# Cutting the weight remainder of the memory pass, the attention passes and the gate unit into one piece instead of four on GpSimd

**Profile.** One profiled execution on the slowest core, in us unless ns is written; L12 is line 12 of the kernel. 1 busy time (PEld: TensorE's weight loads), 2 busy tenths in 40 slices (PEclk: granted clock), 3 DMA queues, 4 the chain that ended last, 5 costly groups with the idle time before them and its releaser, 6 DMA issues.

```text
span 3064.5 us, 52140 instructions
## 1 busy us (share of the span) xinstructions
PE 3034.0 (99%) x20520; PEld 3007.1 (98%) x20520; DVE 1120.4 (37%) x1999; ACT 1121.5 (37%) x1459; POOL 2113.7 (69%) x1321
## 2 busy tenths in 40 slices
PE   9999999999999999999999999999999999999998
PEld 8999999999999999999999999999999999999997
DVE  7844334434422567755611020215222222122213
ACT  6333333333333425435333333334333333333333
POOL 9876666666666857645866666667666666666665
PEclk9999999999999999999999999999999999999999
DMA  7555554555555663323454554545554445444453
GB/s 236 181 152 171 171 168 152 170 171 171 169 170 163 193 220 123 106 76 99 134 156 151 152 150 147 150 144 152 152 151 148 147 150 151 148 147 150 151 150 117
DMA packets 243460, 471.90 MB, mean 154 GB/s; under 512 B 14801, under 2 KB 35857, under 8 KB 241297
## 3 DMA queue, kind: packets, MB, share of 16 engines
q1 hardware_dynamic: 240752, 455.66, 48.6%
q10 hardware_dynamic: 2592, 14.62, 1.3%
HBM read 451.28 MB, written 18.94 MB: 153 GB/s over the span
## 4 chain that ended last, share of the span: by engine, by line
PE 94%; DVE 2%; POOL 2%; ACT 1%; DMA 1%; issue 0%; SPq 0%; POOLq 0%; DVEq 0%; ACTq 0%
PE banks L486 28%; PE banks L488 28%; PE banks L487 27%; POOL wlo L446 2%; PE banks L510 2%; PE banks L512 2%; PE banks L511 2%; PE banks L1405 1%; PE banks L1430 1%; PE banks L524 0%; PE banks L525 0%; PE banks L526 0%; PE banks L1358 0%; PE banks L1346 0%; PE banks L1279 0%; PE banks L1421 0%
## 5 line engine op out<-in xcount | busy, mean ns | idle before, releaser
L446 POOL TENSOR_TENSOR wlo<-raw,whi 128x1024 fp32r<-128x1024 f32 (+4 forms) x1278 | 2080.7, 1647 | 925.4 <-ACT whi L438 924.9
L438 ACT ACTIVATE whi<-raw 128x1024 fp32r<-128x1024 f32 (+3 forms) x837 | 865.1, 1037 | 1768.3 <-PE banks L488 1425.4
L486 PE MATMUL banks<-hhi,whi 128*128 128x320 f32 (+1 forms) x3880 | 1145.9, 309 | 1.6 <-issue 1.1
L487 PE MATMUL banks<-hlo,whi 128*128 128x320 f32 (+1 forms) x3880 | 1143.9, 309 | 0.0
L486 PEld LDWEIGHTS banks<-hhi,whi 128*128 128x128 f32 x3880 | 728.4, 188 | 2.5 <-issue 1.3
L487 PEld LDWEIGHTS banks<-hlo,whi 128*128 128x128 f32 x3880 | 728.7, 188 | 0.2
L488 PE MATMUL banks<-hhi,wlo 128*128 128x320 f32 (+1 forms) x3880 | 657.6, 309 | 0.2 <-POOL wlo L446 0.2
L488 PEld LDWEIGHTS banks<-hhi,wlo 128*128 128x128 f32 x3880 | 590.5, 188 | 0.4 <-POOL wlo L446 0.4
L486 PE MATMUL banks<-phi,whi 128*128 128x320 f32 x1408 | 416.6, 309 | 0.6 <-DVE silu_g L1862 0.6
L487 PE MATMUL banks<-plo,whi 128*128 128x320 f32 x1408 | 416.5, 309 | 0.0
L1821 DVE SCALAR_TENSOR_TENSOR x<-banks,x 128x320 f32<-128x320 f32 x412 | 173.5, 484 | 517.1 <-PE banks L488 517.1
(11 more groups left out here) (327 smaller groups left out, 2841.8 us busy)
## 6 DMA issues: line engine op xcount, KB each, us to landing
raw<-i_ffn_w_gate SPq DMA_DIRECT2D x176, 512.0 KB, 3.7
raw<-i_ffn_w_up SPq DMA_DIRECT2D x176, 512.0 KB, 3.7
raw<-i_ffn_w_down SPq DMA_DIRECT2D x176, 512.0 KB, 3.8
raw<-i_w_in SPq DMA_DIRECT2D x140, 512.0 KB, 3.7
raw<-i_w_post SPq DMA_DIRECT2D x80, 512.0 KB, 3.9
s_operators<-op ACTq DMA_DIRECT2D x8, 1254.0 KB, 5.7
op<-s_operators SPq DMA_DIRECT2D x8, 1254.0 KB, 5.9
raw<-i_w_uq SPq DMA_DIRECT2D x16, 384.0 KB, 3.3
```

The source lines that it names most:

```text
L438: e.activation(whi[:, c % SPL, 0:size], raw[:, slot, 0:size], ACT.Copy).then_inc(w_hi, 1)
L446: ins = e.tensor_tensor(wlo[:, c % SPL, s], raw[:, c % RAW, s], whi[:, c % SPL, s].bitcast(F32), ALU.subtract)
L486: e.matmul(out, wh[:, q, s], ahi[:, k + q, 0:cols], start=first and q == 0, stop=False)
L487: return e.matmul(out, wh[:, q, s], alo[:, k + q, 0:cols], start=False, stop=False)
```

**Old kernel.**

- time, median of 3 (lowest to highest): 3062.04 us (3061.87 to 3063.76)
- the profiled execution: its time, its span: 3066.25 us, 3064.5 us
- busy, of the span: PE, DVE, ACT, POOL: 3034.0 us (99%), 1120.4 (37%), 1121.5 (37%), 2113.7 (69%)
- chain that ended last, share by engine: PE 94%, DVE 2%, POOL 2%, ACT 1%, DMA 1%
- waits of PE between 1190 and 1480 us, the longest first: 3.4 us for `mem_p` L1982 (DVE), 1.7 us in two waits for `mem_p` L1007 (ACT), 1.1 us for `ymf` L1998 (DVE), 1.1 us issue, 0.5 us for `qmT` L2033 (DVE)

**Task.**

```python
def _layer(x, pos, mem_k, mem_v, lat_past, kr_past, h0_re, h0_im, p, blocked):
    x = x + 0.5 * _swiglu(_rmsnorm(x, ...))                        # FFN 1
    z = _rmsnorm(x, p["mix_norm"]) @ p["w_in"]
    u_ssm, c_q, c_kv, k_r, q_mem, gate_pre = jnp.split(z, IN_SPLITS, axis=-1)
    y_ssm, h_re, h_im = _s5(u_ssm, ...)
    y_ssm = jax.nn.gelu(y_ssm)
    y_ssm = y_ssm * jax.nn.sigmoid(y_ssm @ p["ssm_w_glu"] + p["ssm_b_glu"])      # gate unit
    q = _rmsnorm(c_q, p["q_norm"]) @ p["w_uq"]                                   # 16 heads
    k_nope = lat @ p["w_uk"]
    v = lat @ p["w_uv"]
    y_mla = attend(q_nope, q_rope, pos, k_nope, kr, v, k_pos)                    # chunk mask, softmax
    y_mem = _mem_attend(q_mem, mem_k, mem_v)                                     # 4 heads, 256 tokens
    merged = g_ssm * (y_ssm @ p["w_br_ssm"]) + g_mla * (y_mla @ p["w_br_mla"]) + g_mem * (y_mem @ p["w_br_mem"])
    x = x + merged @ p["w_out"]
    x = x + 0.5 * _swiglu(_rmsnorm(x, ...))                        # FFN 2
```

**Patch.** The number of pieces n of a chunk was four for every chunk from CH_Z up to CH_MERGE. It stays four from CH_Z to CH_MLA and becomes one from CH_MLA to CH_MERGE, which is 56 chunks: 24 of 128 x 1024, 16 of 128 x 768 and 16 of 128 x 384.

```diff
         def split_w(e, c, size, i=None, per=0):
 
             wait(e, w_hi, c + 1, i, per)
-            n = 2 if c < CH_FFN1 else 4 if c < CH_FFN1 + 40 or CH_Z <= c < CH_MERGE else 1
+            n = 2 if c < CH_FFN1 else 4 if c < CH_FFN1 + 40 or CH_Z <= c < CH_MLA else 1
             for r in range(n):
                 s = slice(r * size // n, (r + 1) * size // n)
                 ins = e.tensor_tensor(wlo[:, c % SPL, s], raw[:, c % RAW, s], whi[:, c % SPL, s].bitcast(F32), ALU.subtract)
             ins.then_inc(w_lo, 1)
```

**Predicted.** TensorE was taken to bound the kernel where the change acts, with a hole only in the memory pass. 3062.0 - 2.5 us for its first normalisation = 3059.5 us, range 3056.0 to 3063.0.

**After the run.** New time over old: 1.005, so close to no change.

The changed kernel took 3080.11 us, median of 4 (3078.86 to 3084.28), beside 3062.62 us for the kernel before, median of 4 (3061.87 to 3063.76). The ratio is 1.005, 95% interval 1.0038 to 1.0062: slower by about half a per cent, outside the range 3056 to 3063 and on the other side of the forecast. The profiled execution has a span of 3077.1 us, against 3064.5 us before. The traces therefore show 12.6 us of the 17.5 us between the medians: the profiled execution of the kernel before (3066.25 us) lies above its median, that of the changed kernel (3078.86 us) is the fastest of its four.

The account below looks back on a forecast made before the run.

Parts of the forecast that it names:

- TensorE is busy all through the attention passes: Attention passes: TensorE busy 49.97 of 50 us and never waiting for the remainder, so GpSimd time saved beside it is worth nothing.
- GpSimd saves 20 to 25 us: All 56 chunks: fewer instructions take some 20 to 25 us off GpSimd, nearly all beside a busy TensorE.
- The long first normalisation of the memory pass: Memory pass: 6.06 us beside GpSimd's unbroken run of twelve pieces; 1 to 4.7 us expected off, 2.5 us counted.
- the gap that the prediction had named as one way: Memory pass: shorter remainders start GpSimd's run some 2 us earlier or leave a gap in it, shortening the first normalisation.
- The strongest way to the other side: Some 16 heads: one unbroken 2.5 us instruction holds VectorE longer, up to 0.5 us each, about 3070 us; slower 0.08.

**Why the prediction was wrong.**

The main cause is that one piece made a GpSimd instruction 2.4 us long where it was 0.7, and that VectorE's multiplications from SBUF to SBUF waited for it to end. In each of the three attention passes the normalisation of the third of the four heads meets two remainders back to back; it took 5.04 us in place of 2.18, and the copy behind it in VectorE's queue, for which TensorE's transposes wait, came 2.1 us later. TensorE, which had not waited at all in the passes, waited 2.1 us in each and after two of the three ran some products at the lower of its two clock levels. In the traces the stretch of the three passes went from 175.6 to 184.7 us: 6.3 us of waits, and 2.8 us that go with the lower clock. Putting only these two chunks of each pass into one piece cost 9.5 us by the timed ratio (1.0031, interval 1.0019 to 1.0042) and 9.0 us in the passes of its trace; putting only them back into four pieces brought the passes to 174.9 us. With all chunks in one piece but the normalising multiplications left out, 7.0 of the 9.1 us went.

What the chip does there fits the Trainium skill, SBUF — State Buffer, section "Who interferes with whom": VectorE in a two-port mode and GpSimd contend for the same pair of ports, and "Whoever issues first gets the shared pair for the whole instruction". This case's trace agrees: the two held multiplications lasted 2.26 and 2.35 us beside remainders of 2.4 us, while the maxima, which read PSUM, took 1.00 us also beside a remainder, in the run without the normalising multiplications. No row shows in which mode the multiplications ran. One row goes further than a wait for the running instruction: in the kernel before, a multiplication took 5.43 us beside twelve pieces of 0.4 to 0.6 us, past the ends of some ten of them. So the length of one piece does not bound the wait everywhere.

Point by point:

- *TensorE is busy all through the attention passes, so what happens beside it there is worth nothing.* This is the step that failed. In the passes TensorE was never short of the remainder, before or after, but it was fed by VectorE too, and a busy share of 49.97 of 50 us says nothing of how much later VectorE could deliver. The room was about 0.8 us (0.23 us idle in front of the maxima and 0.56 us that a held multiplication gave back), and the third normalisation came 2.86 us later.
- *GpSimd saves 20 to 25 us.* Right: 25.3 us. None of it made the kernel shorter.
- *The long first normalisation of the memory pass gets shorter by 1 to 4.7 us, and 2.5 us of it reach the time.* The first half was right and more (6.06 to 0.98 us), by the gap that the prediction had named as one way: GpSimd ended a remainder of 1.00 us and then waited 3.12 us for a rounding, and the normalisation ran in between. The second was wrong. Four products that form the normalised latent (`latf`), ahead of it in the same queue, took 7.09 us in place of 5.14, and TensorE waited 3.7 us for the memory queries behind them instead of 3.4 us for the normalisation. GpSimd did both: a long unbroken run of short pieces held the one, three long pieces held the other. With only the first three chunks in one piece the products for `latf` again took 7.09 us, TensorE again waited 3.7 us, and the first normalisation again took 0.99 us although the chunks beside it were in four pieces: there the normalisation was short wherever GpSimd had a gap, whatever the length of its pieces.
- *The strongest way to the other side: an unbroken 2.5 us instruction holds VectorE, up to 0.5 us in each of 16 heads, about 3070 us.* The mechanism was named and was the right one, but the way to a slower kernel was given a chance of only 0.08, and the size was spread wrongly; that its 8 us come near the 9 us of the passes is luck. It isn't 16 heads that pay: the other thirteen meet one remainder or none, and TensorE did not wait for them. Three pay, about 3.0 us each with the clock.

How much of the loss lies outside the passes is open. The timed runs put 2 to 8 us there: with the whole memory pass in one piece the kernel took 8 us more by the ratio (1.0026, interval 1.0016 to 1.0036), with everything in one piece but the two chunks of each pass 4.9 us more (1.0016, interval 1.0007 to 1.0025), with the first three chunks alone 2.1 us more (1.0007, interval 0.9998 to 1.0016). The traces show less, +1.6, -0.5 and -2.8 us in the same order, counted from the last projection product. Ahead of that product, in code that no kernel changed, the other seven traces are 0.9 to 6.8 us longer than that of the kernel before, nearly all of it by 160 us of the span. In five of them the largest part is one wait of TensorE at about 150 us, in the first FFN, for a product that stands behind other work in VectorE's queue: it is 3.0 to 4.2 us there, and 0.5 or 0.6 us in the other three traces, those of the kernel before and of the changed kernel among them. The trace with the whole memory pass in one piece, for one, is 8.4 us longer than that of the kernel before, and 6.8 us of it lie there. How often the timed executions meet this wait, and whether the change has a part in it, no run shows. The run without the memory normalisations doesn't settle the rest, since there the wait only moved to a copy. The cause shown for the passes does not rest on this.

**What to carry to other kernels.**

Before an instruction on GpSimd is made longer, list VectorE's SBUF-to-SBUF work that can run beside it, and count for each the room behind it until TensorE needs what follows in the queue; a TensorE at 100% tells nothing of that room. In these passes the length of a piece was about the length of the wait that it imposed, 0.7 or 2.4 us: saving 25 us on an engine that had the time cost 9 us on the one that hadn't. Where one place in a loop pays, put back only that place: two chunks of twelve in four pieces returned the passes to their old length with the rest in one.

**What was not expected of the hardware.**

- A multiplication of three numbers per partition was held as the large ones were: 1.46 us in place of 0.17, to the end of the remainder beside it.
- Short pieces aren't always let pass. Beside eight pieces of 0.70 us three multiplications took 2.18 us together, so VectorE came in between; beside twelve pieces of 0.4 to 0.6 us without a gap one multiplication took 5.43 us, the length of nearly the whole run, in the kernel before, and 5.49 us in the trace with only the two chunks changed.
- A wait of 2.1 us of TensorE was followed by a lower granted clock in two of the three passes (mean 0.76 over 7 us) and not in the first (1.00). In the trace without the normalising multiplications, waits of 0.7 us at the same places were followed by none.
